# Two mixers of a two-part transformer kernel: the pace of VectorE's side work goes from 4 to 5 steps for each weight half-tile

## The diff under test

The argument `rate` of the two mixers on `x` goes from 4 to 5. VectorE takes five steps of side work in each item's body, and by the formula `ln_at` goes from 21 to 17: the two sums of the layer norm stand behind items 17 and 19 of TensorE's program, where they stood behind items 21 and 23. No operation is added or removed, and the mixers on the context tokens keep their own pace.

```diff
         def x_mixer(L, before, opened, early_in, x_ready):
             room = Room(f"mix{L}", 8, before, opened)
-            early, x_done, s = mixer(L, 1, room, room.part, room, banks, opened, 4, 512, 4, 2, early_in, x_ready)
+            early, x_done, s = mixer(L, 1, room, room.part, room, banks, opened, 4, 512, 5, 2, early_in, x_ready)
             room.close()
```

## The program it belongs to

```python
for l in range(DEPTH):                                   # DEPTH = 2
    px = (rmsnorm(x, norm1_g[l]) * (1.0 + sc1) + sh1) @ w_in[l] + b_in[l]
    qx, kx, vx, gtx = mlstm_inputs(px)                   # q, k, v: 4 heads of 128; gates
    h_x, _, _ = mlstm_bidir(qx, kx, vx, gtx, st_f, st_b, True)
    # three groups of channels: mLSTM output (512), spatial gating unit (256), convolution (256)
    y_x = mix_groups(px, h_x, ...)
    x = x + g1 * (y_x @ w_out[l])
    x = x + g2 * swiglu(rmsnorm(x, norm2_g[l]) * (1.0 + sc2) + sh2, w_gu[l], w_down[l])

def conformer_conv(z, w_dw, b_dw, ln_g, ln_b, grid):     # the convolution group
    a, g = jnp.split(z, 2, axis=-1)
    y = a * jax.nn.sigmoid(g)
    y = axial_dwconv(y, w_dw, b_dw)                      # 31 taps along rows, and along columns of a 4 x 64 grid
    return jax.nn.silu(layernorm(y, ln_g, ln_b))
```

## The kernel as it stood

| | before |
|---|---|
| median of 3 runs | 2410.99 us (2410.47 to 2411.35) |
| profiled execution, its own time | 2410.99 us |
| its span | 2409.2 us, 45089 instructions |
| TensorE (PE) busy | 2187.7 us (91%) |
| VectorE (DVE) busy | 1122.5 us (47%) |
| ScalarE (ACT) busy | 886.4 us (37%) |
| mean granted clock of TensorE | 0.948 of full speed |

### Profiler output for the unedited kernel

How to read it: one execution, slowest core, us unless ns; L and a number is a source line. 1 busy time by engine, 2 the same in 40 slices (tenths; PEclk the granted TensorE clock), 3 DMA queues, 4 the chain that set the end, 5 groups by cost and what they waited for, 6 DMA issues and landing times. The chain is left out here.

```text
span 2409.2 us, 45089 instructions
## 1 busy us (share of the span) xinstructions
PE 2187.7 (91%) x19490; PEld 1768.7 (73%) x19490; DVE 1122.5 (47%) x1982; ACT 886.4 (37%) x1491; POOL 51.1 (2%) x94
## 2 busy tenths in 40 slices
PE   7998798998796999889999999886988999998999
PEld 7967465665463997767777776653878998877999
DVE  5355335433432743543333333523765555766554
ACT  4444232233211553332222222242544444544443
POOL 0000000000000000000000000000000000000001
PEclk9998899999897999999999999988988999988999
DMA  8595899999999557749999999999413554513551
GB/s 286 158 329 188 329 423 422 391 424 425 408 416 385 185 193 266 290 194 354 408 405 400 403 420 411 365 382 377 159 53 123 183 176 159 160 54 123 189 168 44
DMA packets 138928, 676.27 MB, mean 281 GB/s; under 512 B 10592, under 2 KB 10848, under 8 KB 76512
## 3 DMA queue, kind: packets, MB, share of 16 engines
q1 hardware_dynamic: 130048, 614.77, 66.2%
q0 software_dynamic: 8672, 58.50, 6.1%
HBM read 672.17 MB, written 1.05 MB: 279 GB/s over the span
## 5 line engine op out<-in xcount | busy, mean ns | idle before, releaser
L463 PE MATMUL bank<-xx,high 128*128 128x256 f32 (+1 forms) x3296 | 625.0, 291 | 29.2 <-DVE xx L624 22.5
L463 PEld LDWEIGHTS bank<-xx,high 128*128 128x128 f32 (+1 forms) x3296 | 517.5, 192 | 83.1 <-issue 60.6
L463 PE MATMUL bank<-xx,low 128*128 128x256 f32 (+1 forms) x1648 | 471.2, 286 | 0.0
L463 PEld LDWEIGHTS bank<-xx,low 128*128 128x128 f32 (+1 forms) x1648 | 317.5, 193 | 1.3
L412 DVE TENSOR_TENSOR low<-lane,high 128x1024 fp32r<-128x1024 f32 (+1 forms) x112 | 130.7, 1170 | 306.4 <-ACT high L401 306.4
L401 ACT ACTIVATE high<-lane 128x1024 fp32r<-128x1024 f32 (+1 forms) x112 | 113.1, 1014 | 292.1 <-PE bank L463 292.1
L463 PE MATMUL bank<-hx,high 128*128 128x256 f32 x1056 | 197.1, 288 | 0.0
L463 PEld LDWEIGHTS bank<-hx,high 128*128 128x128 f32 x1056 | 164.1, 191 | 16.1 <-issue 15.2
L463 PE MATMUL bank<-hx,low 128*128 128x256 f32 x528 | 149.0, 282 | 0.0
L1438 ACT ACTIVATE hs<-bank 64x256 f32<-64x256 f32 x64 | 24.1, 377 | 273.6 <-PE bank L1425 273.4
L463 PE MATMUL bank<-gth,high 128*128 128x256 f32 x384 | 111.5, 290 | 6.9 <-DVE gtl L622 5.2
(11 more groups left out here) (575 smaller groups left out, 4043.5 us busy)
## 6 DMA issues: line engine op xcount, KB each, us to landing
ring__16<-in_expert_gu_blocks SPq DMA_DIRECT2D x63, 1024.0 KB, 10.1
ring__50<-in_expert_gu_blocks SPq DMA_DIRECT2D x32, 1024.0 KB, 13.6
ring__14<-in_expert_gu_blocks SPq DMA_DIRECT2D x32, 1024.0 KB, 10.5
ring__15<-in_expert_gu_blocks SPq DMA_DIRECT2D x32, 1024.0 KB, 12.2
ring__14<-in_expert_down_blocks SPq DMA_DIRECT2D x32, 1024.0 KB, 7.4
ring__15<-in_expert_down_blocks SPq DMA_DIRECT2D x32, 1024.0 KB, 8.0
ring__149<-in_expert_gu_blocks SPq DMA_DIRECT2D x32, 1024.0 KB, 9.8
ring__150<-in_expert_gu_blocks SPq DMA_DIRECT2D x32, 1024.0 KB, 10.8
```

The lines of the kernel that those rows point to most:

```text
L463: done = pe.matmul(out, a.bitcast(F32R), b.bitcast(F32R), start=it["start"] and k == 0 and q == 0 and not halves, stop=stop)
```

## Timing with the edit

The edit cost 1.4% of the run time.

The changed kernel took 2447.32 us (median; 2442.11 to 2448.26) beside 2411.17 us for the kernel before: a ratio of 1.0141, 95% interval 1.0122 to 1.0158, so it is slower by about 34 us by the ratio (36 by these medians). The forecast of 2434 us had the direction, and the time lies 5 us above the top of its range. The profiled execution took 2446.2 us, its span is 2444.4 us (35.2 more than before), with a mean granted clock of TensorE of 0.94.

What follows compares the result with a forecast made beforehand. TensorE sets the end in each projection, VectorE has no lead left: 3.1 + 7.7 = 10.8 us for one mixer, 21.6 for two, plus about 1 us each for the clock, gives 2434 us, range 2424 to 2442.

Steps and rivals of the forecast that it cites:

- eight taps moved ahead of the low part of item 16: Each mixer's projection: VectorE makes 20 convolution steps, not 12, before this low part; TensorE gets item 16 about 3.1 us later.
- the sum would wait 7.7 us: Layer norm's first sum, behind item 17: TensorE arrives at about 1737.5, VectorE's taps end near 1745.2, a 7.7 us wait.
- The forecast's way to the other side: VectorE makes up eight taps in earlier gaps, so waits only replace present ones: about 2411 us; same time had chance 0.03.
- nothing behind would give the wait back: Behind the first sum: TensorE had no idle time for splitting to fill, only one short wait at the projection's end.
- about 1 us for each mixer: Behind the idle stretch: a lower granted clock may add about 1 us for each mixer, an estimate.

## Afterwards

### Why the forecast had the direction and the waits, but not the size

- Main cause of the measured slowdown (2447.3 us against 2411.2, ratio 1.0141): TensorE meets the first sum of the convolution's layer norm behind item 17 of the projection's 26 half-tiles of weights instead of item 21, and stands still for 7.6 us in each mixer until VectorE has made the convolution's last tap. With five steps for each item but the sums left in their old place the kernel took 2420.9 us beside 2414.2 (ratio 1.0029), so of the 34 us by the ratio about 27 hang on the place of the sum and 7 on the pace.

- The forecast said that eight taps moved ahead of the low part of item 16 (VectorE's half of splitting that item's weights) would delay TensorE by 3.1 us in each mixer. Right: its waits for low parts grew from 0.3 to 3.2 us and from 1.0 to 3.9, 2.9 us in both mixers, and they are 3.2 and 4.1 us when only the pace is changed.

- It said that the sum would wait 7.7 us, by counting VectorE's 23 steps and four low parts still owed. Right: 7.6 us in both mixers. It held because VectorE has no idle time in that stretch (7.46 us busy in 7.50), so its end is a plain sum of durations. The forecast's way to the other side, in which VectorE makes up the taps in earlier gaps and the last one lands near item 17's end, did not come: that tap ended 7.4 us after TensorE had finished item 17.

- It said that nothing behind would give the wait back. Right: with the wait over, TensorE was busy to the end of the projection, where the wait for ScalarE's last eviction is 0.69 us before and after.

- The step that failed is the granted clock, a term of the forecast's sum: "about 1 us for each mixer", an estimate for which it named no row. The mechanism that it named, a lower clock behind the idle stretch, was right, and the term was mis-sized by a factor of about four. In the profile the waits explain 10.5 us of the 15.1 and 16.9 us that the two projections grew by; the rest is 4.6 and 6.4 us, most of it matmuls at a lower clock. In the idle stretch of 7.5 us the granted clock is 0.68, where it was 1.00 just before, and in the 9.2 us behind it 0.70: a mixture of the two levels, 1.2 and 2.4 GHz. When 60 extra matmuls kept TensorE busy through the wait, that next stretch ran at 1.00 in both mixers and took 2.7 and 2.6 us less, and the kernel took 2434.9 us beside 2447.2 on the same chip. The forecast's 1 us is too small for that stretch alone. It also has nothing for the dip that the kernel before shows in the spatial gating unit's matmuls, which is longer in the changed kernel: from there to the end of the projection the same work took about 29.5 us before and 30.9 with the change (29.8 and 31.2 in the second mixer). Together that is 2.7 + 1.4, about 4.1 us for each mixer. That the idle stretch is what makes this later dip longer is likely, but not settled: with the wait filled the work took 27.9 to 28.3 us in three of four profiled mixers, and 31.2 in the fourth.

- The Trainium skill's page "TensorE: Matmul & The Clock Gate", section "HAM oscillation — how this bites in real kernels", describes this for a loop with a wait between bursts of matmuls: the wait drops the clock, the next burst starts at the lower one, and the extra time is half of the throttled time. The trace agrees in the stretch behind the wait: 512-wide matmuls follow one another at 0.43 us up to 1752.4 us and at 0.23 from there, half of the 5.3 us since 1747.1 is 2.65, and with the wait filled the stretch took 2.7 us less.

- With 4.1 us for each mixer in place of 1, the forecast's sum is 2411 + 21.6 + 8.2 = 2441 us. The 6 us to the measured time of 2447 us are not settled. In the profile 1.6 us of them stand at the second mixer's start, where the first 54 matmuls took 7.96 us instead of 6.36 (6.6 and 9.1 in two executions of the kernel with the wait filled, so the time there varies with the execution), and 3.2 us lie outside the two projections, 1.9 of them ahead of the first work that the change touches.

- One rival was that at five steps for each item VectorE hands over its low parts so late that TensorE starves wherever the sum stands. A run rules it out: with five steps and the sums in their old place TensorE waited 3.2 us for low parts in the first mixer and 4.1 in the second, and nothing of the 7.6 us moved there. With four steps and the sums two items earlier the sum waited 2.1 and 2.8 us for the last tap, though that kernel's time (ratio 1.0010, 0.9998 to 1.0021) cannot be told from the one before.

### What to carry to other kernels

Where one constant sets both how fast an engine works something off and where another engine picks it up, check both ends against the clock time at which the work will really be ready: doing five steps for each item instead of four brought the last tap forward by 3.6 us (from 66.5 to 62.9 us after the start of the first mixer's projection), but the consumer by 17.8 (from 73.2 to 55.4, where TensorE came to it). An in-order engine turns a consumer that is placed too early into an idle stretch at once. Price such a stretch on TensorE with the matmuls behind it: here 7.6 us of waiting came with some 4 us more at a lower granted clock, 2.7 of them right behind the wait.

### What the runs showed of the hardware

The granted clock fell in a stretch in which TensorE was busy throughout, too: during the spatial gating unit's small matmuls (64 columns of weights, 128 elements wide, 32 in the profile) in the kernel before, 6.60 us busy in 6.60, it was 0.83, and 0.74 in the 8.9 us behind. With the idle stretch ahead of them the loss there was larger (30.9 us to the end of the projection, about 29.5 for the same work before), so the change was paid for in two places. The second of them changes with the execution: with the idle stretch filled by matmuls the same work took 27.9 to 28.3 us in three profiled mixers and 31.2 in a fourth, where the clock was 0.68 in these small matmuls and 0.68 in the 9.0 us behind them.
